# Table reads and weight loads reordered in an eight-core retention and attention encoder kernel

### What does this kernel compute?

```python
for i in range(DEPTH):                       # 2
    u = rms_norm(h, norm_mix[i])
    if i % 2 == 0:
        h = h + retention_mixer(u, w_in, w_out, decay_fwd, decay_bwd, cos_r, sin_r)
    else:
        h = h + attention_mixer(u, w_in, w_out, q_gain, k_gain, cos_a, sin_a)
    u = rms_norm(h, norm_mlp[i])
    h = h + square(relu(u @ w1[i])) @ w2[i]  # 1024 -> 4096 -> 1024
return rms_norm(h, final_norm)
```

### Which lines change?

1. **Opening, SP**: from x3 on, the x reads wait until v's first weights have landed. **POOL**: the second load (q and k of head 0) waits for x13 instead of x4; the third for the rotary tables; the other three of the six move into head 0, where a load stands after each of the four rotary blocks instead of one after them all.
2. **Between retention and feed-forward, POOL**: `load_weights(4)` becomes one load after the wait for `p_o` 5, one after the wait for 9, then (sequence 0) the wait for 12 and `tables_in(0)`, then two loads.
3. **Tables**: `attention_tables` is gone. Its parts 0 to 3 are formed in the first quarter of `mlp(0, 0)`, one product after each of POOL's 16 squares; its second half (reads, parts 4 to 7 with their writes) stands after those squares, between two pairs of weight loads.
4. **Last quarter of mlp(s, 0)**: POOL's weight load moves ahead of the kv work. The vector engine does `norm_after(14)` after `kv_products(10)` and `kv_sums(10)`. ScalarE's `norm_sums(15)` moves behind attention's first exponential.

```diff
 # scalar_program, mlp
-                            u_free(s, 1, c)
-                            norm_sums(c, U[:, c % 2, :], s, 4)
+                            if c < 15:
+                                u_free(s, 1, c)
+                                norm_sums(c, U[:, c % 2, :], s, 4)
 # scalar_program, attention
                     e.activation(PT[n % 3], P2(2 * (n % 2)), AF.Exp, scale=128.0 ** -0.5).then_inc(a_exp, 1)
+                    if n == 0:
+                        u_free(s, 1, 15)
+                        norm_sums(15, U[:, 1, :], s, 4)
 # vector_program, mlp
-                            norm_after(s, l, c - 1)
+                            if c < 15:
+                                norm_after(s, l, c - 1)
                             kv_products(s, c - 5)
                             kv_sums(s, c - 5)
+                            if c == 15:
+                                norm_after(s, l, c - 1)
 # gpsimd_program, retention_head
                 for tb in (3, 2, 1, 0):
                     rope_unit(hh, tb, 1)
                     rope_unit(hh, tb, 0)
-                if hh == 0:
-                    load_weights()
+                    if hh == 0:
+                        load_weights()
 # gpsimd_program: attention_tables() removed, in its place
+            def table_part(i, part):
+                if i == 0 and part == 0:
+                    e.wait_ge(m_qkg, 16)
+                if i % 4 == 0 and part == 0:
+                    e.wait_ge(m_csa, 16 * (i // 4 + 1))
+                    e.wait_ge(m_csb, 16 * (i // 4 + 1))
+                if i > 0 and part == 0:
+                    e.wait_ge(m_atw, 16 * i)
...
+                if part == 3:
                     ins.then_inc(g_at, 1)
                     tables_out(i)
 # gpsimd_program, mlp
                             relu_square(s, l, q, t, m)
+                            if s == 0 and l == 0 and q == 0:
+                                table_part(t, m // 2)
...
                     if l == 0 and q == 3:
+                        load_weights()
                         for c in range(5, 16):
...
-                            if c == 5:
-                                load_weights()
...
+                    elif s == 0 and l == 0 and q == 0:
+                        load_weights(2)
+                        tables_in(1)
+                        for i in range(4, 8):
+                            for part in range(4):
+                                table_part(i, part)
+                        load_weights(2)
 # gpsimd_program, end
             load_weights()
-            e.wait_ge(m_xs[4], 16)
+            e.wait_ge(m_xs[5], 32)
             load_weights()
-            e.wait_ge(m_xs[2], 32)
+            e.wait_ge(m_cos, 16)
+            e.wait_ge(m_sin, 16)
             load_weights()
-            e.wait_ge(m_xs[7], 32)
-            load_weights(3)
             for s in range(NSEQ):
                 for h in range(4):
                     retention_head(s, h)
+                e.wait_ge(p_o, 16 * s + 5)
+                load_weights()
+                e.wait_ge(p_o, 16 * s + 9)
+                load_weights()
                 if s == 0:
-                    attention_tables()
-                load_weights(4)
+                    e.wait_ge(p_o, 12)
+                    tables_in(0)
+                load_weights(2)
 # sync_program, opening
                 if c == 1:
                     gain(0, 0)
+                if c == 3:
+                    e.wait_ge(m_ring[slot_of[("v", 0, 0, 0)]], 16)
```

More of the change, by code:

```diff
@@ L1584, in tables_out @@
                             in_=TQA.rearrange("p a b c d -> p a (b c d)")).then_inc(m_atw, 16)
-            def attention_tables():
-                tables_in(0)
-                e.wait_ge(m_qkg, 16)
-                for i in range(8):
-                    if i == 4:
-                        tables_in(1)
-                    if i % 4 == 0:
-                        e.wait_ge(m_csa, 16 * (i // 4 + 1))
-                        e.wait_ge(m_csb, 16 * (i // 4 + 1))
-                    if i > 0:
-                        e.wait_ge(m_atw, 16 * i)
-                    c = 2 * (i % 4)
-                    for w in range(2):
-                        for m in range(2):
-                            gv = QKG[:, 2 * m:2 * m + 2, :]
-                            ins = e.tensor_tensor(
-                                TQA[:, :, m, w, :].rearrange("p a (b c) -> p a b c", c=64),
-                                CSA[:, w, c:c + 2, :].unsqueeze(2).to_broadcast([128, 2, 2, 64]),
-                                gv.unsqueeze(1).to_broadcast([128, 2, 2, 64]), op=ALU.mult)
+            def table_part(i, part):
[6 more added lines that the diff above has]
+                    e.wait_ge(m_atw, 16 * i)
+                c, w, m = 2 * (i % 4), part // 2, part % 2
+                gv = QKG[:, 2 * m:2 * m + 2, :]
+                ins = e.tensor_tensor(
+                    TQA[:, :, m, w, :].rearrange("p a (b c) -> p a b c", c=64),
+                    CSA[:, w, c:c + 2, :].unsqueeze(2).to_broadcast([128, 2, 2, 64]),
+                    gv.unsqueeze(1).to_broadcast([128, 2, 2, 64]), op=ALU.mult)
+                if part == 3:
                     ins.then_inc(g_at, 1)
```

### What does the profiler show before the change?

How to read it: one execution, slowest core, us unless ns; L and a number is a source line. 1 busy time by engine, 2 the same in 40 slices (tenths; PEclk the granted TensorE clock), 3 DMA queues, 4 the chain that set the end, 5 groups by cost and what they waited for, 6 DMA issues and landing times.

```text
span 3854.9 us, 59716 instructions; the slowest of 8 cores (3810.7 to 3854.9 us)
## 1 busy us (share of the span) xinstructions
PE 3761.2 (98%) x20480; PEld 1832.0 (48%) x20480; DVE 1604.5 (42%) x2374; ACT 1624.4 (42%) x2827; POOL 1032.5 (27%) x931
## 2 busy tenths in 40 slices
PE   7999998999999999999999999999999999999999
PEld 3444443444445665444444444444444466644444
DVE  4545562333354334322255755432223633342224
ACT  3534551222246886111236554421113488831113
POOL 2434453221134200122214544311122431021111
PEclk8889999999999999999999999999999999999999
DMA  9221249624336231322382222883122453113212
GB/s 186 46 43 39 54 85 200 117 48 100 88 62 100 54 56 31 69 44 44 39 191 45 42 46 46 146 150 54 23 44 37 93 91 55 34 35 61 44 23 88
DMA packets 406467, 275.14 MB, mean 71 GB/s; under 512 B 269696, under 2 KB 366080, under 8 KB 405664
## 3 DMA queue, kind: packets, MB, share of 16 engines
q0 software_dynamic: 97552, 116.53, 19.2%
q1 hardware_dynamic: 305168, 142.21, 17.1%
q10 hardware_dynamic: 3456, 12.58, 1.3%
HBM read 275.46 MB, written 41.94 MB: 82 GB/s over the span
## 4 chain that ended last, share of the span: by engine, by line
PE 85%; DVE 3%; ACT 3%; DMA 3%; issue 3%; SPq 2%; POOL 1%; ACTq 0%; DVEq 0%; POOLq 0%
PE psall L349 79%; PE psall L348 5%; DMA sb_uT<-sb_U 2%; SPq L1721 2%; ACT sb_M L1066 1%; DMA sb_ring<-ret_w_in 1%; DVE sb_st L1188 1%; DVE sb_U L1116 0%; DVE sb_M L1403 0%; ACT sb_U L813 0%; PE psall L417 0%; DVE sb_M L1259 0%; ACT sb_M L893 0%; DMA sb_M<-yg_scr 0%; ACT sb_st L791 0%
## 5 line engine op out<-in xcount | busy, mean ns | idle before, releaser
L349 PE MATMUL psall<-sb_uT,sb_ring 128*128 128x512 bf16 x5120 | 1130.9, 382 | 1.6 <-ACT sb_M L809 0.8
L349 PE MATMUL psall<-sb_ring,sb_M 128*128 128x512 bf16 x5056 | 1102.3, 380 | 22.9 <-DVE sb_M L1259 19.5
L349 PE MATMUL psall<-sb_ring,sb_uT 128*128 128x512 bf16 x3328 | 844.3, 389 | 11.5 <-DMA sb_uT<-sb_U 2.8
L349 PEld LDWEIGHTS psall<-sb_ring,sb_M 128*128 128x128 bf16 x5056 | 495.5, 98 | 624.1 <-issue 31.3
L349 PEld LDWEIGHTS psall<-sb_uT,sb_ring 128*128 128x128 bf16 x5120 | 502.4, 98 | 609.3 <-issue 40.9
L973 ACT ACTIVATE sb_M<-psall 128x512 f32<-128x512 f32 x512 | 305.0, 597 | 1117.7 <-PE psall L349 1109.0
L1259 DVE TENSOR_TENSOR sb_M<-sb_M,psall 128x1024 f32<-128x1024 f32 x288 | 351.4, 1221 | 615.2 <-PE psall L349 594.9
L1066 ACT ACTIVATE sb_M<-psall 128x1024 bf16<-128x1024 f32 x512 | 512.7, 1023 | 58.5 <-PE psall L349 38.9
L1569 POOL TENSOR_TENSOR sb_M<-sb_M 128x512 bf16<-128x512 f32 x256 | 267.1, 1044 | 1003.1 <-ACT sb_M L973 1003.1
L349 PEld LDWEIGHTS psall<-sb_ring,sb_uT 128*128 128x128 bf16 x3328 | 328.9, 100 | 422.4 <-issue 98.2
L1274 DVE TENSOR_TENSOR sb_M<-sb_M 128x512 bf16<-128x512 f32 x256 | 180.4, 705 | 645.9 <-ACT sb_M L973 645.7
(11 more groups left out here) (101 smaller groups left out, 2301.2 us busy)
## 6 DMA issues: line engine op xcount, KB each, us to landing
sb_ring<-mlp_w POOLq DMA_DIRECT2D x64, 1024.0 KB, 12.5
sb_M<-x SPq DMA_DIRECT2D x40, 512.0 KB, 5.6
sb_ring<-ret_w_in POOLq DMA_DIRECT2D x16, 1024.0 KB, 11.5
yg_scr<-sb_M SPq DMA_DIRECT2D x128, 128.0 KB, 1.8
y<-sb_M SPq DMA_DIRECT2D x32, 512.0 KB, 3.9
sb_M<-x ACTq DMA_DIRECT2D x24, 512.0 KB, 7.9
sb_ring<-ret_w_in POOLq DMA_DIRECT2D x16, 512.0 KB, 11.6
sb_ring<-ret_w_out POOLq DMA_DIRECT2D x8, 1024.0 KB, 8.9
```

The costliest lines, as they stand in the source:

```text
L349: return e.matmul(out, w, x, start=start, stop=stop)
```

### What were the times without the change?

| | |
|---|---|
| median of the 3 runs | 3824.63 us |
| the runs | 3819.76, 3824.63, 3860.54 us |
| the profiled execution's own time | 3856.51 us |
| its span (slowest core, core 0) | 3854.9 us |
| spans of cores 0 to 3, granted clock | 3854.9, 3844.2, 3848.5, 3830.9; 0.981, 0.982, 0.988, 0.988 |
| spans of cores 4 to 7, granted clock | 3810.7, 3819.6, 3811.5, 3818.5; 0.995 each |

### What did the forecast say?

TensorE, busy 98% of the span, was taken as the bound. Terms +1.5 +0.5 -12 +8 -2.5 -9 sum to -13.5 us: profiled 3856.5 becomes 3843, median 3824.63 becomes 3811; range 3798 to 3841.

### Did it help?

New time over old: 0.9955, so close to no change.

Against the kernel before, the changed kernel takes 0.9955 of the time, with a 95% interval from 0.9941 to 0.9969. On 3824.63 us that is 3807, 17 us less (12 to 23), where 3811 was forecast. It is within 1%. The profiled execution took 3807.53 us, its slowest core is core 6.

What follows compares the result with a forecast made beforehand.

Steps and rivals of the forecast that it cites:

- the likeliest case: Whole run: the forecast itself, a median of 3804 to 3818 us; chance 0.5.
- Part 1, the opening: Start of v's product: v's weights land sooner but x tile 3 later; +1.5 us, plus 0.5 for spread loads.
- Part 2, the output stage: Sequence 0's retention output: table reads and writes no longer share the DMA with x tiles, transposes and weights; -12 us.
- The spread slots: Output stage: waits for tiles 5, 9 and 12 change nothing, since the loads' slots free only after all 16 tiles; 0.
- Part 3, the wait for the table: First feed-forward: POOL's wait for the table holds squares, relu and then PE; stall 6 plus slower clock 2, +8 us.
- T: First feed-forward: when the table lands, taken as R+18.5, R being the output stage's end; ends R+15 and R+22.
- with all four loads: Rival in the first feed-forward: table reads land only with all four weight loads, +26 instead of +8, 3829; chance 0.08.
- The second half: First feed-forward: the tables' second half ends at R+110, before PE's next quarter at R+120, so hidden.
- Part 4: Last feed-forward quarter and attention's start, both sequences: earlier weight load -2.5 us, earlier first exponential and kv products -9 us.
- The gain was not eaten: Denies the rival that the table wait eats a smaller output-stage gain, -4 instead of -12, giving 3819; chance 0.2.
- the table did not come early: Denies the rival that the table lands at R+15 in the feed-forward, stall 2, giving 3805; chance 0.1.
- a granted clock of 0.996 to 0.998: Answers the whole-run rival that a lower granted clock (0.981) falls into most runs, median near 3841; chance 0.12.

Runs made afterwards that it cites:

- a1: Against the changed kernel, x tile 3 goes out ahead of SP's wait for v's first weights; 3808.7 us against 3807.5, cores' spans 3793.9 against 3796.4 on the mean.
- h2: Against the changed kernel, attention tables made whole in sequence 0's output stage again, x tile 3 ahead of the wait for v's weights; ratio 0.9941 to the kernel before.
- g2: Against the changed kernel, x tile 3 ahead, first table reads behind the last retention head, four weight loads behind the first two table writes; 0.991 of the kernel before.
- b1: Against the changed kernel, table reads issued ahead of the second layer's weight loads, behind the output stage; cores' spans 3801.2 us against 3796.4 on the mean.

### Why was the prediction right or wrong?

The total was 4 us off, inside the likeliest case (3804 to 3818). That is partly luck: three terms were too small, and they are of both signs. The total also hides where the gain comes from. The move of the tables, parts 2 and 3 together, is -14.4 + 10.2 = -4.2 us by the columns; between a1 and h2, which have the same opening and the same part 4, the tables in the feed-forward win 10.3 us in the output stage and lose 9.2 in the phase, and the cores' spans are 3793.9 and 3794.5 on the mean. Nearly all of the 17 us is part 4's 14.5, and moving the tables pays only once the stall is gone (g2).

**Part 1, the opening, +2.0.** Measured +1.9 at the output's begin, and -2.1 when undone. PE's start on core 0 came at 27.82, in the interval named. The steps held too: v's weights were in at 19.5 on core 0 (SP, which waits for them, issues x tile 3 at 19.61), where I had 20, and x tile 3 is what is late, taken up at 24.45 where I had 23.7, since it took 4.8 us to land and not 3.6. The way to the 20 was wrong: the 10.4 us of the earlier trace rows is the median of four loads, not the time of a pair; on core 0 the loads of a pair alone landed 8.3 and 12.5 us after issue. The loads spread over the rotary blocks cost nothing that shows, where I took 0.5: tile 2 is 1.9 us late already. The a1 kernel shows that the same wait put one tile later wins 3.6 us. Head 0's q and k weights, issued at 41.73 on core 6, were in at 62.2, and PE began with them at 65.82 after 0.82 us for ScalarE.

**Part 2, the output stage, -12.** The right place and cause, and a size somewhat small: -14.4 in the profiles and -14.2 between h2 and g2. I named the late x tile alone; the transposes of `yg_scr` and the clock have their share (above). I took the difference between the two sequences, 12.2; after the change sequence 0's stage (117.2) is even a little below the 118.7 of sequence 1. The writes carry about half by themselves, reads and writes together 9 or more. Whether the remaining 3 to 5 us are POOL's products or the longer stretch over which the old transfers lay, no run tells, since single cores scatter by more.

**The spread slots, 0.** Shown: POOL waited 117.94 us, to R, and the output stage without those waits (b1, g2: 118.0 and 116.0) is the same.

**Part 3, the wait for the table, +8.** The place (cover 15.7 us, forecast 15.5), the chain (PE goes on at T+2.7, as forecast) and the slower clock behind it hold: on core 6 the phase is 11.5 us above its 55.3, of which 8.7 are the stall, and the 184 products behind it took 42.58 us instead of 39.8, at a granted clock of 0.93. The step that was mis-sized is T: R+21.7 on core 6 where I took R+18.5, within my end of R+22. The second w2 load was in at R+17.2, as forecast (R+17.5), and the last table read 4.5 us behind it, where I had 2.8. The reason I gave for taking 1 or 2 us off the row of R+20, that next-sequence x loads would be missing, was not borne out. Measured +10.2 on the mean. The w2 loads landed as in the rows of before: 15.8 us for the second, on core 6. The rival "with all four loads" falls as I had it: the reads came before the w1 loads, which landed 24.6 and 30.6 us after issue. But the same mechanism, one transfer behind big loads, is what b1 ran into with the write. What I never priced is that the order within these seven issues was open: reads first and loads behind the writes costs nothing. The second half was hidden, as forecast: its last write is issued at 759.85, R+111, where I had the end at R+110.

By the Trainium skill (DMA: Bandwidth & Descriptors, "Anatomy of one DMA — SWDGE (gpsimd) path") the w2 pair would have been in 11.6 us after issue, an estimate from that page; the trace has 15.8, and the measurement decides. That page's advice to issue early and wait late ("Rules for kernel authors") held where it was tried: with the reads issued 104 us ahead of R (g2) their wait is gone. The stall went only with the move of the loads besides (b1, g2).

**Part 4, -2.5 and -9.** Both right in kind, both small. The load's place is worth 5.4 us in both sequences, not 2.5: I took what the waits on core 0 summed to the earlier trace rows, and other cores lose more (some 5 us in one sequence at most). The order on ScalarE is worth 9.6. The 4.5 per sequence was 5 less a chain of later transposes, and a wait of that kind (1.60 us for sb_uT<-sb_G on core 6) does stand there now; the whole 5 arrived all the same. That VectorE's order has a share, the kv products before tile 14's scale, was wrong: 0.

**The rivals.** The gain was not eaten (part 2 is large on the mean), the table did not come early (T was late, not R+15; with the pair's 12.5 us alone that rival would have had about R+17, an estimate), the reads did not wait for all four loads, and the cores of the execution shown have a granted clock of 0.996 to 0.998.

**Sum.** Too small by 2.4 (part 2) and 3.0 (part 4, 14.5 for 11.5) on the one side and 2.2 (part 3) on the other, and 0.1 too large in part 1: -13.5 becomes -16.8, the sum of the columns.

### What carries over to other kernels?

In one engine's DMA queue the order of issue is a schedule: a 256 KB read behind two 1 MB weight loads, and a 512 KB write behind four, landed only when these had, so put the small transfer that somebody waits for ahead, and the big one as late as its own due time allows (here it was in 20 us before it was wanted). When a wait is removed by reordering, look for the next transfer on the same engine that the same loads will hold up: b1 made the reads early and moved the stall to the write, at twice its length. A wait that holds traffic back for the sake of one load should stand behind the last transfer that is needed at the same time as that load (x tile 3). And when a change has several parts, price each by its own kernel: here the part that looks largest, the tables, paid about 4 us or less net, and two small reorderings 14.5.

### What did the runs show of the hardware?

With the tables' traffic in the output stage the DMA engines moved more per second, and each x tile still took longer to land: on core 7 the mean throughput was 177 GB/s before and 157 in the changed kernel, and the median time to landing of an x tile 9.6 and 6.4 us. The queues of that stage in the changed kernel, core 7, 523.1 to 639.6 us (packets, MB, share of the 16 engines):

```profile
q1 hardware_dynamic: 40542, 10.87, 63.3%
q10 hardware_dynamic: 1728, 6.29, 22.3%
q0 software_dynamic: 1040, 1.05, 9.1%
```

The queue with many small packets (40542 for 10.87 MB, 268 bytes each) takes 63% of the DMA engines' time for 59% of the bytes, and q10 moves its 6.29 MB, in packets of 3.6 KB, with 22%: per byte the small ones take 1.6 times as much. Beside them 4 MB of writes and 1 MB of reads more, a good quarter of the 18.3 MB that the stage moves, lengthened it by 9 us, and by 14 with POOL's products between them. By which of the queues they delay the x tiles was not tried.
